# Expert gate and up weights laid out so that each partition reads and writes one 8 KB run

**Trace summary.** How to read it: one execution, slowest core, us unless ns; L and a number is a source line. 1 busy time by engine, 2 the same in 40 slices (tenths; PEclk the granted TensorE clock), 3 DMA queues, 4 the chain that set the end, 5 groups by cost and what they waited for, 6 DMA issues and landing times.

```text
span 880.7 us, 12509 instructions
## 1 busy us (share of the span) xinstructions
PE 796.8 (90%) x4888; PEld 614.5 (70%) x4888; DVE 381.5 (43%) x750; ACT 273.8 (31%) x513; POOL 75.6 (9%) x100
## 2 busy tenths in 40 slices
PE   5899999999999899999999868998788888878995
PEld 3789889797697798999998657544344444434873
DVE  3659333645576525965475475211111111113433
ACT  5445432221221233534333423221111211114332
POOL 3000030210300301000001420000000000000211
PEclk9999999998899999999999969999989989998997
DMA  9453333553533734445442393999999999996001
GB/s 287 119 144 97 103 94 96 195 176 96 204 96 96 251 96 157 144 147 144 155 155 74 129 349 96 338 369 364 369 363 369 364 368 367 365 370 259 1 0 61
DMA packets 133457, 176.76 MB, mean 201 GB/s; under 512 B 6227, under 2 KB 117171, under 8 KB 133412
## 3 DMA queue, kind: packets, MB, share of 16 engines
q1 hardware_dynamic: 127956, 155.99, 54.4%
q0 software_dynamic: 5456, 20.15, 6.4%
HBM read 165.15 MB, written 10.97 MB: 200 GB/s over the span
## 4 chain that ended last, share of the span: by engine, by line
PE 64%; SPq 11%; DVE 9%; DMA 9%; ACT 4%; issue 2%; POOL 0%; DVEq 0%; ACTq 0%
PE bank L558 9%; PE bank L559 9%; PE bank L560 9%; DMA egu<-in_w_up_dram 8%; PE bank L859 6%; SPq L488 6%; SPq L485 6%; PE bank L969 4%; PE bank L712 3%; PE bank L870 3%; ACT w_hi L1020 2%; DVE w_lo L1443 2%; PE bank L830 2%; PE bank L651 2%; PE bank L949 2%
## 5 line engine op out<-in xcount | busy, mean ns | idle before, releaser
L859 PE MATMUL bank<-egu,xb 128*64 128x256 f32 x1024 | 137.8, 430 | 36.0 <-DMA egu<-in_w_up_dram 32.8
L1443 DVE TENSOR_TENSOR w_lo<-wring,w_hi 128x1024 fp32r<-128x1024 f32 x84 | 102.6, 1225 | 133.4 <-ACT w_hi L1020 133.1
L558 PE MATMUL bank<-h_hi,w_hi 128*128 128x320 f32 x448 | 140.3, 313 | 9.7 <-DVE h_lo L1431 4.9
L1020 ACT ACTIVATE w_hi<-wring 128x1024 fp32r<-128x1024 f32 x84 | 88.5, 1057 | 169.5 <-PE bank L560 161.9
L559 PE MATMUL bank<-h_lo,w_hi 128*128 128x320 f32 x448 | 140.8, 314 | 0.0
L859 PEld LDWEIGHTS bank<-egu,xb 128*64 128x64 f32 x1024 | 83.4, 154 | 81.4 <-issue 30.6
L560 PE MATMUL bank<-h_hi,w_lo 128*128 128x320 f32 x448 | 139.4, 311 | 0.0
L558 PEld LDWEIGHTS bank<-h_hi,w_hi 128*128 128x128 f32 x448 | 85.9, 192 | 13.7 <-issue 7.4
L559 PEld LDWEIGHTS bank<-h_lo,w_hi 128*128 128x128 f32 x448 | 85.6, 191 | 0.1
L560 PEld LDWEIGHTS bank<-h_hi,w_lo 128*128 128x128 f32 x448 | 85.6, 191 | 0.0
L1833 DVE TENSOR_TENSOR sg<-sg,bank 128x128 f32<-128x128 f32 x32 | 9.2, 288 | 135.8 <-ACT sg L1206 135.8
(11 more groups left out here) (393 smaller groups left out, 1266.4 us busy)
## 6 DMA issues: line engine op xcount, KB each, us to landing
wring<-in_w_in_dram SPq DMA_DIRECT2D x32, 1024.0 KB, 5.7
egu<-in_w_gate_dram SPq DMA_DIRECT2D x32, 1024.0 KB, 11.3
egu<-in_w_up_dram SPq DMA_DIRECT2D x32, 1024.0 KB, 13.7
ed<-in_w_down_dram SPq DMA_DIRECT2D x32, 1024.0 KB, 12.2
cbuf<-in_state_mlstm_C_dram POOLq DMA_DIRECT2D x4, 2048.0 KB, 8.4
out_dram<-cbuf POOLq DMA_DIRECT2D x4, 2048.0 KB, 8.4
wring<-in_w_sout_dram SPq DMA_DIRECT2D x4, 1024.0 KB, 5.2
wring<-in_w_a_dram SPq DMA_DIRECT2D x4, 1024.0 KB, 5.2
```

The costliest lines, as they stand in the source:

```text
L558: pe.matmul(bk[:, 0:T], w[:, k, 0, :], hi[:, k, 0:T], start=(k == 0), stop=False)
L859: last = pe.matmul(b_gu[s][j * CAP:(j + 1) * CAP, 0:FE], xb[:, s, k, :], egu[s][:, k, :, j * P:(j + 1) * P], start=(k == 0), stop=(k == KD ...
L1020: last = act.activation(hi[:, :, c, :], w[:, :, c * P:c * P + P], ACT.Copy)
L1443: last = dve.tensor_tensor(lo[:, :, a], w[:, :, a], hi[:, :, c, :].bitcast(F32), ALU.subtract)
```

**Starting point.**

| What | Value |
|---|---|
| Time, median of 3 runs (range) | 883.78 us (878.57 to 886.87) |
| Time of the profiled execution; its span | 882.49 us; 880.7 us |
| Busy in the span: PE, DVE, ACT, POOL | 796.8, 381.5, 273.8, 75.6 us |
| Mean granted TensorE clock, as a share of full speed | 0.950 |
| Moved by DMA | 176.76 MB in 133,457 packets, 117,171 of them under 2 KB |
| Issue to landing, median: gate, up, down (1 MB each) | 11.3, 13.7, 12.2 us |
| DMA share of PE's idle time before L859 | 32.8 us (up weights), 24 times |
| Move out of PSUM to `hn` (ACT, L1192), mean of one | 0.68 us, 6 times, started 498.8 to 502.0 us |
| Split on GpSimd (L1404), mean of one | 1.28 us, 6 times, the last one started at 509.8 us |

**Computes.**

```python
D_MODEL = 1024; N_EXPERTS = 32; D_EXPERT = 256

def hierarchical_moe(h, w_rg, b_rg, w_re, b_re, w_gate, w_up, w_down):
    ...                                    # combine: (tokens, 32), two weights per token, from the router
    for e in range(N_EXPERTS):
        he = jax.nn.silu(hf @ w_gate[e]) * (hf @ w_up[e])     # w_gate[e], w_up[e]: (1024, 256)
        out = out + combine[:, e:e + 1] * (he @ w_down[e])    # w_down[e]: (256, 1024)
    return out.reshape(shp)
```

**Patch.** In the buffers of gate and up weights the gate matrix now lies in front of the up matrix, and each partition p takes the eight neighbouring rows 8p to 8p+7 of a matrix, 8 KB in DRAM and 8 KB in the partition. The matmuls pick the same columns through another stride. Matmul k then contracts over the features 8p+k, so the token features are put into that order: ScalarE writes `hn` permuted (its store steps over 512 bytes for each element) as it reads PSUM, and GpSimd splits it in eight runs of 64 elements in place of one run of 512. The down weights are loaded as before.

```diff
-            egu[s] = new(f"egu{s}", [P, KD, 2, FE])
+            egu[s] = new(f"egu{s}", [P, 2, KD, FE])
...
-                    sp.dma_start(egu[s][:, :, j, :], row(w, e).rearrange("a (k p) c -> p (a k) c", p=P)).then_inc(signal, 16)
+                    sp.dma_start(egu[s][:, j, :, :], row(w, e).rearrange("a (p k) c -> p (a k) c", p=P)).then_inc(signal, 16)
...
-                        last = pe.matmul(b_gu[s][j * CAP:(j + 1) * CAP, 0:FE], xb[:, s, k, :], egu[s][:, k, :, j * P:(j + 1) * P],
+                        last = pe.matmul(b_gu[s][j * CAP:(j + 1) * CAP, 0:FE], xb[:, s, k, :], egu[s][:, :, k, j * P:(j + 1) * P],
...
-                act.activation(hn[:, i, 512 * j:512 * j + 512], acc(f)[:, :], ACT.Copy, scale=rc[:, i:i + 1]).then_inc(acc_empty["act"], 1)
+                act.activation(hn[:, i, :].rearrange("t (k p) -> t p k", p=P)[:, 64 * j:64 * j + 64, :],
+                               acc(f)[:, :].rearrange("t (p k) -> t p k", k=KD), ACT.Copy, scale=rc[:, i:i + 1]).then_inc(acc_empty["act"], 1)
...
-                a = hn[:, i, 512 * j:512 * j + 512]
-                go(pool.tensor_copy(hn_hi[:, i, 512 * j:512 * j + 512], a))
-                pool.tensor_tensor(hn_lo[:, i, 512 * j:512 * j + 512], a, hn_hi[:, i, 512 * j:512 * j + 512].bitcast(F32), ALU.subtract)\
-                    .then_inc(hn_split, 1)
+                mine = lambda t: t[:, i, :].rearrange("t (k p) -> t k p", p=P)[:, :, 64 * j:64 * j + 64]
+                a = mine(hn)
+                go(pool.tensor_copy(mine(hn_hi), a))
+                pool.tensor_tensor(mine(hn_lo), a, mine(hn_hi).bitcast(F32), ALU.subtract).then_inc(hn_split, 1)
```

**Forecast.** The prediction took DMA to bound the expert stage from about 550 to 792 us. With 28 experts each 0.92 us shorter, 26 us less, and the start and tail unchanged, it forecast 858 us, range 851 to 867.

**After the run.** New time over old: 0.9671, so faster.

| | Before | After |
|---|---|---|
| Time, median (range) | 883.64 us (878.57 to 886.87, 4 runs) | 854.26 us (853.36 to 854.70, 4 runs) |
| Profiled execution; its span | 882.49 us; 880.7 us | 853.85 us; 851.8 us |
| Mean granted TensorE clock, share of full | 0.950 | 0.972 |
| DMA packets; of them under 2 KB | 133,457; 117,171 | 76,112; 51,635 |
| `hn` out of PSUM on ScalarE (L1192), median of one | 0.68 us | 1.13 us |

The ratio of the times is 0.9671 (95% interval 0.964 to 0.9703): 29.4 us less.

A forecast was written before the change was run, and what follows sets the result against it.

The forecast's parts named there:

- The bound: Expert stage, about 550 to 792 us: DMA bound, 8.6 us of loads per expert against 6.3 us on TensorE.
- The gain per expert: Gate and up loads, 2.10 MB: from 6.0 us to 5.1, so 0.9 to 1.0 us less, period near 7.6 us.
- The number of experts that gain: Streaming stretch of 242 us at 8.6 us each: 28 experts gain 0.92 us each, 26 us in all.
- The permuted features: Permuted move and split before the gather: end near 511 us, 14 us ahead, so even a doubled cost stays hidden.
- the tail is unchanged: Stretch after the last expert: claimed to take the same time as before, so no gain or loss there.
- a use of slack: Half-clock experts, 5.4 us per gate/up group instead of 3.6: the gain would shrink if TensorE ran out of slack.
- The way to the other side: Gate and up loads: 8 KB writes into one partition serialise, about 330 GB/s, adds 9 us: 893 us; slower by over 1% 0.03.

**Why the prediction was right.**

It forecast 858 us (851 to 867) and faster; measured were 854.26 against 883.64 us, 29.4 us less.

**The main cause is the number of DMA packets in a stage that DMA bounds.** A packet is one piece that a DMA engine moves. The gate and up weights of each expert went from 2,048 packets of 1 KB to 256 of 8 KB. The rate in the expert stage rose from 367 to 417 GB/s and the period of an expert fell from 8.58 to 7.53 us. It takes both halves of the change: with gate and up merely apart in the buffer the kernel took 880.5 us, with neighbouring rows merely read together 881.3 us, both with the old number of packets and the old rate. With runs of 2 KB on both sides it took 864.6 us, at 394 GB/s and 7.98 us per expert. All three periods fit one fixed cost of 9.4 ns per packet on each of the 16 DMA engines: 64 packets fewer per engine took 0.60 us off, 48 fewer a further 0.45. That SyncE's issuing set the rate instead, no run tests alone, but the traces speak against it: the unchanged down load took 3.54 us to issue before and 0.38 after, and the engines were at a share of 0.98 or more in every microsecond of the stream before.

**The bound: right.** The forecast was that DMA bounds the expert stage before and after. In both kernels the up weights end the wait ahead of every gate/up group from about 617 us on. Before, the wait was 2.2 us after a group at full clock and 0.5 after one at half clock; after, it was 1.1 to 1.2 us and never vanished.

**The gain per expert: right in kind, a little small.** From 349 GB/s for runs of 1 KB and 410 for 4 KB the forecast took a fixed cost of some 9 ns per packet, which the runs confirm at 9.4. By its own figures (47 ns for 1 KB and 160 for 4 KB, so 9.3 ns a packet and 37.7 ns per KB) 8 KB gives 422 GB/s, but gate and up were then put at 410 to 415, and the period at 7.6 us, 0.92 us saved. Measured is 1.05 us: taking the 9.4 ns per packet out of the period after, 32 packets per engine or 0.30 us, leaves 3.146 MB in 7.23 us, 435 GB/s, and so 422 GB/s for packets of 8 KB. The Trainium skill, "DMA: Bandwidth & Descriptors", "Where 436 GB/s comes from", puts the ceiling of the 16 ports into SBUF at 435.2 GB/s. The traces agree: the fit leaves 435 GB/s once the packet cost is taken out. The Trainium skill, "DMA: Bandwidth & Descriptors", "Why small descriptors are slow (HBM only)", names a fixed overhead of about 3 cycles per packet. At the 850 MHz that the Trainium skill gives on that page for the fabric that is an estimate of 3.5 ns; the measured 9.4 ns is nearly three times that, and the measurement decides.

**The number of experts that gain: one too many, and a half-clock group that was not foreseen.** The forecast counted 28 experts from 550 us on. From the gather of the token rows to the last gate/up group the trace is 26.8 us shorter, which is 25.5 experts at 1.05 us. Most of what is missing is not a matter of loads. In this trace the second gate/up group ran at half clock, 5.36 us against 3.67 in the trace before, and the loads that wait for its buffer went out that much later. The kernel with neighbouring rows alone, at the old rate, had such a second group too, and there the same stretch took 268.3 us in place of 266.4. With these 1.9 us added the gain would be 28.7 us, 27 experts. The kernel with 2 KB runs, whose second group ran at full clock, gives that count as well: 266.4 - 250.3 = 16.1 us at 0.60 us each. The first loads of the stretch gained little, since TensorE freed the buffers too slowly (347 GB/s from 553 to 574 us, 415 after that). These are single traces. That the forecast of 28 x 0.92 = 26 us met the measured 26.8 is in part luck: a gain per expert put too low stood against a count one too high and 1.9 us that it did not have.

**The permuted features: right.** The store out of PSUM rose from 0.68 to 1.13 us for each of six pieces, and the last split ended near 513.7 us, 13.7 us ahead of the gather. The kernel that has this part and the old packets was not slower than before (881.3 us).

**The step that failed: the tail is unchanged.** It wasn't. From the start of the last gate/up group to the end of the span there were 88.7 us before and 84.7 after: the group took 5.36 us before and 3.67 after, the combination matmuls 13.53 and 11.99, and the turn of the expert outputs between them 0.7 us more before, since TensorE ran at half clock (1.2 of 2.4 GHz) in parts of them before and at full clock after. The forecast saw the half-clock groups only as a use of slack. When four small matmuls per expert filled the waits of the kernel before, the clock stayed full from there to the end of the combination, the loads kept their pace, and the tail was 84.7 us too. The 4 us are no fixed amount. With the 2 KB runs the clock also held through the stage but fell in the turn and in the combination, and the tail was 87.3 us. And with gate and up merely apart, where half-clock groups went on all through the stage, the last group and the combination happened to run at full clock and the tail was 85.3 us; with neighbouring rows alone it was 87.1. So which of these stretches fall to half clock is in part chance. The forecast of 858 missed 854.3 us by about the size of this term. The extra matmuls moved the median by 3.4 us, which two edits that change no rate did nearly as well (2.4 and 3.2 us), so in the medians the size of this part isn't settled; against those two kernels the whole change is worth 26 to 27 us, the gain of the streaming stage.

**The way to the other side: did not come.** Writes of 8 KB into one partition were to serialise and lower the rate to 330 GB/s; the stage ran at 417 GB/s. TensorE did not run out of slack either.

**What to carry to other kernels.**

Where loads bound a stage, count packets as well as bytes, and look at the rate in windows of 1 us: stretches with other run lengths in the same stream price the change before it is made. A run must be contiguous in DRAM and in SBUF at once; one side alone changes neither packets nor rate here. If a contraction runs over the rows, any order of them is allowed, so neighbouring rows can share a partition as long as the other operand is permuted off the critical path; then multiply the gain per step by the steps that really wait for loads, leaving out those at the start that the compute engine paces.

**What the runs showed of the hardware that was not expected.**

- The packet cost is the same over the whole range measured: 9.4 ns between 1 and 2 KB, and 9.4 ns between 2 and 8 KB. A single packet of 8 KB has no further penalty that shows.
- Of the sides of a load the one with the shorter runs decides: 8 KB written contiguously from reads of 1 KB, and 8 KB read contiguously into writes of 1 KB, both gave the packet count of 1 KB runs and 363 to 370 GB/s.
- Waits of 2.2 us before a gate/up group were nearly always followed by a group at half clock, and those of 1.1, 1.2 and 1.6 us never in these traces. It is no strict rule: with gate and up merely apart and with neighbouring rows alone, one group each after 2.20 us of waiting ran at full clock, and the second group, after 1.9 to 2.0 us, ran at half clock in three of six traces.
- A ScalarE store that steps over 512 bytes per element took 1.13 us for 128x512 float32, against 0.68 us contiguous.
- SyncE's time to issue a load says more of the queue ahead than of the load: 3.54 us before and 0.38 after for the same 256 packets of down weights.
- Executions differ ahead of the change by more than expected: over six traces the gather began between 524.2 and 531.8 us. A comparison of spans is best made from a point that the change doesn't move, here the gather.
